# Value products of token tiles 3, 4 and 5 ahead of the turned ones, value units ahead of seven block additions, in a sparse-attention decoder layer

## The chip, the cores and the metric

One Trainium2 chip, all 8 NeuronCores, one launch. Each core computes 128 of the 1,024 output rows and needs nothing from the others. The metric is the device time in microseconds (us) of the slowest core.

## What is computed

The reference is one decoder layer over 1,024 tokens of width 1,024: `u @ w_in` gives queries, keys, values and gates of two attention mixers; their outputs are projected, gated and merged; then a layer norm, a squared-ReLU MLP of width 4,096 and a second norm. The part that the change touches is this:

```python
q_a, kc, vc, ks, vs, kw, vw, g_a, q_b, k_b, v_b, gate_a, gate_b = jnp.split(u @ w_in, split_offsets(), axis=-1)
...
def compress_blocks(blocks, pos, w1, w2):
    h = jax.nn.gelu(jnp.einsum('bclgd,ldf->bcgf', blocks + pos[:, None, :], w1))
    return jnp.einsum('bcgf,fd->bcgd', h, w2)
```

`kc` and `vc` are cut into overlapping blocks of 32 tokens, a position embedding is added, and a small MLP compresses each block. `vs`, `vw` and `v_b` are the values of the selected blocks, of the window of 512 and of the window of 128.

## The kernel before, in words

**Precision.** Every float32 product is made of three matmuls of fp32r halves: high by high, high by low, low by high. ScalarE (ACT) writes the high part of a tensor with a copy, VectorE (DVE) the low part with a subtraction. For the weights these are `split` on both engines (lines 732 and 966), half a unit at a time. The weights come as 65 units; `v0` and `v1` are the two value units (4 row tiles of 408 columns each, 408 being three kinds of values and the gates), `q0` to `q3` the query units before them, `cmp_w1_0` to `cmp_w1_3` the four units of the compression MLP after them. SyncE loads each unit when the products of the unit that held its buffer are done.

**Engines.** Each engine has its instructions in an order written out by hand up to the compression MLP; from there a planner's list (`ORDER`) sets the order for the attention. Both kernels have the same list. Engines wait on semaphores, and a wait holds up all that is queued behind it on its engine.

**The stretch around the change.** On TensorE (PE): the queries (`q0` to `q3`); the values of token tiles 0 to 2 in turned form, weights stationary and 384 tokens moving (24 matmuls, semaphore `vt_done`); then six groups in the list `VALUES`: tile 3, tile 4, the turned group (three transposes of `vt_rows`, line 1369), and tiles 5, 6 and 7, each of the tiles with 24 matmuls (256, 256, 256, 384 and 408 columns). After tile 3 the swa queries are transposed, after the turned group the nsa queries (line 1346, four transposes each). Then `hidden_piece` begins: 24 matmuls for each of the four `cmp_w1` units.

On DVE, from the low parts of `q3` on: `blocks(0)` adds the position embedding to the key blocks (four instructions, line 1002), low parts of `v0`, of the swa keys (974), of `v1`, then `blocks(1)` for the value blocks (four more), `blocks_low(0)` (`cx_lo`, 1008), low parts of `cmp_w1_0`, of the swa queries (984), of value group 0 (992), `blocks_low(1)`, groups 1 and 2, nsa queries, groups 3, 4 and 5. Then DVE waits for `t_slc_ready`, makes `t_cmp` (1043) and the gate correction (1049), and goes on with the low parts of `cmp_w1_1`, `cmp_w1_2` and so on.

On GpSimd (POOL): when the nsa queries are transposed (`q_turned` at 2), it issues the load of the key positions into `t_slc` (line 678), subtracts the query position (681), masks with an affine select (683, which sets `t_slc_ready`), and derives `t_swa` (686) and, after DVE's `t_cmp`, the compressed table (689).

**What guards what.** Turned values are written to PSUM bank 0, which `kc` holds until `blocks(0)` has read it (`cx_ready` at 4); tile 5 goes to bank 2, which `vc` holds until `blocks(1)` has (`cx_ready` at 8). The swa queries are transposed into the bank of the swa keys, so PE waits for their low parts. Tile 7 goes to bank 1 when the low part of the turned group is out of it. Tile 7's first 12 matmuls free `v0`, its last `v1`.

Of the kernel before, what the change touches and what calls it, by code (L numbers as in the profile page):

```python
# [27 lines left out]
P = 128  # L28
# [4 lines left out]
KV = 2  # L33
# [251 lines left out]
def layer(nc, x_t, x_own, key_token, query_token, weights, cmp_w2, cmp_pos, sinks, ln, out):  # L285
# [116 lines left out]
    IDLE_BANK = 7  # L402

    VT_BANK = 0
    VALUES = [((3,), 5), ((4,), 6), ((0, 1, 2), 1), ((5,), 2), ((6,), 0), ((7,), 1)]
    TURNED_GROUP = [blocks[0] for blocks, _ in VALUES].index(0)
    Y_BANK, MT_BANK = (0, 2), 4
    HT_BANK, UP_BANK, UT_BANK = (0, 1, 4, 5), (2, 3), (4, 5)
# [124 lines left out]
    def hi_of(n):  # L533
        return unit(w_hi, HI_SLOT, n)
# [183 lines left out]
    def _(act):  # L718
# [57 lines left out]
        split(U["v1"])  # L776
        act.wait_ge(unit_done, U["q3"] + 1)
        act.activation(q_rows[:, 1, :], ps[:, Q_BANK[1], :], ACT.Copy).then_inc(q_copied[1], 1)
        blocks_high(0)
        split(U["cmp_w1_0"])  # L780

        act.wait_ge(vt_done, 1)
        act.activation(vt_rows[:, :], ps[:, VT_BANK, 0:TURNED_TOKENS], ACT.Copy).then_inc(vt_copied, 1)
        queries_high("swa")
        for group in range(len(VALUES)):
            if group == 3:
                queries_high("nsa")
            if group == 1:
                blocks_high(1)
            if group == len(VALUES) - 1:  # L790

                act.wait_ge(unit_done, U["v1"] + 1)
                act.activation(gate[:, :], ps[:, VALUES[group][1], 3 * KVW:VALUE_COLS], ACT.Sigmoid).then_inc(gate_ready, 1)
            values_high(group)
# [162 lines left out]
    def _(dve):  # L957
# [34 lines left out]
            dve.tensor_tensor(v_all[:, slots, HEAD_DIM:2 * HEAD_DIM], found, v_all[:, slots, 0:HEAD_DIM],  # L992
                              ALU.subtract).then_inc(v_lo_ready, 1)

        def blocks(kind):

            dve.wait_ge(pos_in, 16)
            dve.wait_ge(edge_ready, kind + 1)
            for g in range(KV):
                for parity in range(2):  # L1000
                    rows = slice(parity * HEAD_DIM, (parity + 1) * HEAD_DIM)
                    dve.tensor_tensor(cx_raw[kind][rows, :, g * CB:(g + 1) * CB - 1], block_tokens(kind, g, parity),  # L1002
                                      pos_t[rows, kind, :].unsqueeze(2).to_broadcast([HEAD_DIM, CT, CB - 1]),
                                      ALU.add).then_inc(cx_ready, 1)

        def blocks_low(kind):
            dve.wait_ge(cx_hi_ready, kind + 1)
# [16 lines left out]
        for name in ("q0", "q1", "q2", "q3"):  # L1024
            split(U[name])
        dve.wait_ge(unit_done, U["kb"])
        blocks(0)
        split(U["v0"])
        keys_low("swa", KB_BANK)
        split(U["v1"])  # L1030
        blocks(1)
        blocks_low(0)
        split(U["cmp_w1_0"])
        queries_low("swa")
        for group in range(len(VALUES)):
            if group == 3:
                queries_low("nsa")
            if group == 1:
                blocks_low(1)
            values_low(group)  # L1040

# [229 lines left out]
    def _(pe):  # L1271
# [76 lines left out]


        pe.wait_ge(ident_ready, 1)  # L1350
        pe.wait_ge(cx_ready, 2 * KV)
        for k in range(KT):
            n, t = U["v0"] + k // (KT // 2), k % (KT // 2)
            weights_ready(n, t)
            done = product([ps[:, VT_BANK, 0:TURNED_TOKENS]], hi_of(n)[:, t, 0:P], lo_of(n)[:, t, 0:P],
                           [xh[:, k, 0:TURNED_TOKENS]], [xl[:, k, 0:TURNED_TOKENS]], k == 0, k == KT - 1)
        done.then_inc(vt_done, 1)

        for group, (blocks, bank) in enumerate(VALUES):
            if group < 2:  # L1360
                pe.wait_ge(q_copied[group], 1)
            elif group == TURNED_GROUP + 1:
                pe.wait_ge(cx_ready, 2 * 2 * KV)
            elif group == TURNED_GROUP + 3:
                pe.wait_ge(v_lo_ready, TURNED_GROUP + 1)
            if group == TURNED_GROUP:
                pe.wait_ge(vt_copied, 1)
                for b in blocks:
                    done = pe.transpose(ps[:, bank, b * P:(b + 1) * P], vt_rows[:, b * P:(b + 1) * P], ident[:, :])
                done.then_inc(v_done, 1)  # L1370
                turn_queries("nsa")
                continue
            b, = blocks
            cols = VALUE_COLS if b == KB - 1 else KVW * VALUE_KINDS[b]
            tokens = slice(b * P, (b + 1) * P)
            for k in range(KT):
                n, t = U["v0"] + k // (KT // 2), k % (KT // 2)
                done = product([ps[:, bank, 0:cols]], xh[:, k, tokens], xl[:, k, tokens], [hi_of(n)[:, t, 0:cols]],
                               [lo_of(n)[:, t, 0:cols]], k == 0, k == KT - 1)
                if b == KB - 1 and t == KT // 2 - 1:  # L1380
                    done.then_inc(unit_done, 1)
            if b < KB - 1:
                done.then_inc(v_done, 1)
            if group == 0:
                pe.wait_ge(k_lo_ready["swa"], 2 * KV)
                turn_queries("swa")

        def project_window_keys():
            pe.wait_ge(v_lo_ready, TURNED_GROUP + 2)
            project_keys(U["kw"], [ps[:, KW_BANK + half, 0:WIN_KEYS // 2] for half in range(2)], WIN0,  # L1390
                         WIN_KEYS // 2).then_inc(unit_done, 1)

# [385 lines left out]
```

## Time and profile before

| what | value |
|---|---|
| median of 3 runs | 305.37 us (305.23 to 306.53) |
| the profiled execution's own time | 305.96 us |
| its span on the slowest core (core 6) | 304.2 us |
| spans of the eight cores | 300.2 to 304.2 us |
| PE busy | 288.4 us (95%) |
| DVE busy | 248.9 us (82%) |
| ACT busy | 211.4 us (69%) |
| POOL busy | 45.9 us (15%) |

A span runs from a core's first to its last instruction; the time holds 1.76 us beside it. Times in rows are us from the start of the core's span. PE, ACT, DVE, POOL are TensorE, ScalarE, VectorE, GpSimd. An operand is written as output<-inputs. A merged row gives its start, its length and the number of instructions; what stands in square brackets is the engine's idle time ahead of the row and who ended it.

### The profile page before, as it was taken

What the parts mean: (1) busy time and instruction counts of PE and PEld (TensorE: products, weight loads), DVE (VectorE), ACT (ScalarE), POOL (GpSimd) and SP (SyncE); (2) the same over time, 40 slices, a digit from 0 to 9 for tenths busy, and PEclk for the clock granted to TensorE, in tenths of its full rate; (3) what the DMA queues carried; (4) which work ended last, traced back from release to release, by engine and by line L of the source; (5) the groups of instructions that cost most, each with busy time, mean ns of one, the idle gap of its engine ahead of it and who ended that gap; (6) DMA issues with size and microseconds to landing.
All of it is one profiled execution on the core that took longest, in us unless ns stands there. A gap on an engine that the chain in (4) does not pass through costs nothing.

```text
span 304.2 us, 4130 instructions; the slowest of 8 cores (300.2 to 304.2 us)
## 1 busy us (share of the span) xinstructions
PE 288.4 (95%) x1466; PEld 236.4 (78%) x1466; DVE 248.9 (82%) x375; ACT 211.4 (69%) x329; POOL 45.9 (15%) x55
## 2 busy tenths in 40 slices
PE   7899996999999999999999999989999999999990
PEld 3488885999999887688787876658788888888880
DVE  2387859996986969999996996478899879779695
ACT  3465577374777688998799983506899779779430
POOL 4003000027011510692545000000000000000000
PEclk9999997999999999999999999999999999999998
DMA  6999699023694048404565999999999999999001
GB/s 141 303 334 302 252 282 331 33 69 115 203 331 183 0 180 334 181 0 140 200 214 180 291 319 350 314 342 346 330 348 324 319 318 324 343 333 375 31 2 69
DMA packets 14949, 71.37 MB, mean 235 GB/s; under 512 B 1424, under 2 KB 1696, under 8 KB 8528
## 3 DMA queue, kind: packets, MB, share of 16 engines
q1 hardware_dynamic: 14624, 70.36, 69.5%
q0 software_dynamic: 304, 0.74, 0.9%
q8 instruction: 12, 0.20, 0.3%
q14 instruction: 9, 0.07, 0.1%
HBM read 70.57 MB, written 0.52 MB: 234 GB/s over the span
## 4 chain that ended last, share of the span: by engine, by line
PE 71%; DVE 18%; DMA 5%; issue 2%; ACT 1%; POOL 1%; SPq 0%; DVEq 0%
PE ps L1276 46%; PE ps L1324 7%; PE ps L1599 5%; DVE w_lo L966 4%; PE ps L1477 3%; DVE cx_raw L1002 3%; PE ps L1464 3%; DMA x_raw<-x_t 3%; PE ps L1449 2%; DMA w_raw<-w_q 2%; DVE pt_lo L1108 2%; DVE p_wc L1092 2%; DVE cx_lo L1008 1%; PE ps L1651 1%; PE ps L1673 1%
## 5 line engine op out<-in xcount | busy, mean ns | idle before, releaser
L966 DVE TENSOR_TENSOR w_lo<-w_raw,w_hi 128x1024 fp32r<-128x1024 f32 (+3 forms) x122 | 133.4, 1145 | 12.0 <-ACT w_hi L732 11.4
L732 ACT ACTIVATE w_hi<-w_raw 128x1024 fp32r<-128x1024 f32 (+3 forms) x122 | 113.0, 982 | 13.0 <-DMA w_raw<-w_q 7.5
L1276 PE MATMUL ps<-w_hi,u_hi 128*128 128x512 f32 (+1 forms) x68 | 25.8, 379 | 0.0
L1276 PE MATMUL ps<-w_hi,u_lo 128*128 128x512 f32 (+1 forms) x68 | 25.6, 377 | 0.0
L1276 PE MATMUL ps<-w_lo,u_hi 128*128 128x512 f32 (+1 forms) x68 | 25.6, 377 | 0.0
L1108 DVE TENSOR_TENSOR pt_lo<-ps,pt_hi 128x512 fp32r<-128x512 f32 (+1 forms) x32 | 21.2, 683 | 2.8 <-ACT pt_hi L832 2.6
L1276 PE MATMUL ps<-w_hi,turned_hi 128*128 128x512 f32 x56 | 22.5, 402 | 0.0
L1276 PE MATMUL ps<-w_hi,turned_lo 128*128 128x512 f32 x56 | 21.9, 391 | 0.0
L1276 PE MATMUL ps<-w_lo,turned_hi 128*128 128x512 f32 x56 | 21.8, 390 | 0.0
L832 ACT ACTIVATE pt_hi<-ps 128x512 fp32r<-128x512 f32 (+1 forms) x32 | 18.1, 595 | 1.9 <-PE ps L1464 1.7
L1276 PE MATMUL ps<-w_hi,xh 128*128 128x256 f32 (+3 forms) x56 | 18.7, 335 | 0.1
L1276 PE MATMUL ps<-w_hi,xl 128*128 128x256 f32 (+3 forms) x56 | 18.5, 330 | 0.0
L1276 PE MATMUL ps<-w_lo,xh 128*128 128x256 f32 (+3 forms) x56 | 18.5, 330 | 0.0
L1276 PE MATMUL ps<-xh,w_hi 128*128 128x320 f32 (+3 forms) x48 | 15.8, 356 | 2.7 <-DVE w_lo L966 2.7
L1017 DVE TENSOR_TENSOR xl<-x_raw,xh 128x1024 fp32r<-128x1024 f32 (+1 forms) x9 | 10.0, 1107 | 8.8 <-ACT xh L768 8.6
L709 POOL TENSOR_SCALAR p_wc<-p_wc,row_s,gate 128x640 f32<-128x640 f32 (+1 forms) x16 | 15.9, 1009 | 6.1 <-DVE row_s L1103 6.1
L1276 PE MATMUL ps<-xl,w_hi 128*128 128x320 f32 (+3 forms) x48 | 15.4, 348 | 0.0
L1276 PE MATMUL ps<-xh,w_lo 128*128 128x320 f32 (+3 forms) x48 | 15.4, 347 | 0.0
L768 ACT ACTIVATE xh<-x_raw 128x1024 fp32r<-128x1024 f32 (+1 forms) x9 | 8.7, 966 | 9.0 <-DMA x_raw<-x_t 9.0
L1276 PEld LDWEIGHTS ps<-w_hi,u_hi 128*128 128x128 f32 x68 | 12.8, 188 | 2.6 <-issue 0.3
L1276 PEld LDWEIGHTS ps<-w_hi,u_lo 128*128 128x128 f32 x68 | 12.8, 188 | 2.4
L1276 PEld LDWEIGHTS ps<-w_lo,u_hi 128*128 128x128 f32 x68 | 12.8, 188 | 2.3
(198 smaller groups left out, 657.7 us busy)
## 6 DMA issues: line engine op xcount, KB each, us to landing
w_raw<-w_up SPq DMA_DIRECT2D x16, 1024.0 KB, 20.0
w_raw<-w_down SPq DMA_DIRECT2D x16, 1024.0 KB, 22.0
w_raw<-w_gate SPq DMA_DIRECT2D x8, 1024.0 KB, 6.9
w_raw<-w_q SPq DMA_DIRECT2D x4, 1024.0 KB, 8.0
w_raw<-w_cmp_w SPq DMA_DIRECT2D x4, 1024.0 KB, 8.1
w_raw<-w_branch SPq DMA_DIRECT2D x4, 1024.0 KB, 5.8
w_raw<-w_out SPq DMA_DIRECT2D x4, 1024.0 KB, 14.1
x_raw<-x_t SPq DMA_DIRECT2D x7, 512.0 KB, 11.9
```

The source lines that it names most:

```text
L709: pool.tensor_scalar(row, row, row_s[:, c:c + 1], 1.0 if what == "swa" else gate[:, column:column + 1], ALU.mult, ALU.mult).then_inc(probs ...
L732: act.activation(hi_of(n)[:, tiles], unit(w_raw, RAW_SLOT, n)[:, tiles], ACT.Copy).then_inc(w_hi_ready, 1)
L832: act.activation(pt_hi[t % PT_RING][0:rows, :, :], ps[0:rows, T_BANKS[t % 2], :].rearrange("p (r q) -> p r q", r=R), ACT.Copy).then_inc(pt ...
L966: dve.tensor_tensor(lo_of(n)[:, tiles], unit(w_raw, RAW_SLOT, n)[:, tiles], hi_of(n)[:, tiles], ALU.subtract).then_inc(w_lo_ready, 1)
L1002: dve.tensor_tensor(cx_raw[kind][rows, :, g * CB:(g + 1) * CB - 1], block_tokens(kind, g, parity), pos_t[rows, kind, :].unsqueeze(2).to_br ...
L1017: dve.tensor_tensor(xl[:, k, cols], x_raw[:, k, cols], xh[:, k, cols], ALU.subtract).then_inc(xl_ready, 1)
L1108: dve.tensor_tensor(pt_lo[t % PT_RING][0:rows, :, :], ps[0:rows, T_BANKS[t % 2], :].rearrange("p (r q) -> p r q", r=R), pt_hi[t % PT_RING] ...
L1276: done = pe.matmul(to, stat, moving[columns], start=first and n == 0, stop=last and n == 2)
L1324: done = pe.matmul(to, (hi_of if hi_w else lo_of)(n)[:, t, columns], (xh if hi_x else xl)[:, k, c], start=k == 0 and hi_w and hi_x, stop=k ...
L1464: done = pe.transpose(ps[0:rows, T_BANKS[t % 2], r * P:(r + 1) * P], probs(u)[:, r, at:at + rows], ident[:, :])
L1477: done = pe.matmul(ps[:, OUT_BANK, :], value_block(u, i)[0:rows], pt[t % PT_RING][0:rows, :, :].rearrange("p r q -> p (r q)"), start=first ...
L1599: done = pe.matmul(sum_part(i), turned[:, k, :], raw_of(n)[:, t, SUM_PARTS[i]], start=k == 0, stop=k == KT - 1)
```

## The change

It reorders. No instruction is added or taken away, and no buffer moves. On PE the groups of tile 3 and tile 4 come first, right behind the queries, then the turned values, then tile 5, then the transposes of the turned group and of the nsa queries, then tiles 6 and 7. `VALUES` has tile 5 as its group 2 and the turned group as group 3. On DVE one of the eight block additions stays ahead of `v0`; `v1` follows `v0` at once, then the swa keys, and the other seven additions. `blocks_low(0)`, `cmp_w1_0` and `blocks_low(1)` go in between later value groups. ACT follows: `blocks_high(0)` behind group 0, the copy of the turned values and `blocks_high(1)` ahead of group 2, the nsa queries behind the turned group. The window keys' wait keeps its meaning (group 2's low part, as tile 5 now is).

```diff
--- before.py
+++ after.py
@@ -402,7 +402,7 @@
     IDLE_BANK = 7
 
     VT_BANK = 0
-    VALUES = [((3,), 5), ((4,), 6), ((0, 1, 2), 1), ((5,), 2), ((6,), 0), ((7,), 1)]
+    VALUES = [((3,), 5), ((4,), 6), ((5,), 2), ((0, 1, 2), 1), ((6,), 0), ((7,), 1)]
     TURNED_GROUP = [blocks[0] for blocks, _ in VALUES].index(0)
     Y_BANK, MT_BANK = (0, 2), 4
     HT_BANK, UP_BANK, UT_BANK = (0, 1, 4, 5), (2, 3), (4, 5)
@@ -776,17 +776,17 @@
         split(U["v1"])
         act.wait_ge(unit_done, U["q3"] + 1)
         act.activation(q_rows[:, 1, :], ps[:, Q_BANK[1], :], ACT.Copy).then_inc(q_copied[1], 1)
-        blocks_high(0)
         split(U["cmp_w1_0"])
-
-        act.wait_ge(vt_done, 1)
-        act.activation(vt_rows[:, :], ps[:, VT_BANK, 0:TURNED_TOKENS], ACT.Copy).then_inc(vt_copied, 1)
         queries_high("swa")
         for group in range(len(VALUES)):
-            if group == 3:
+            if group == 1:
+                blocks_high(0)
+            if group == 2:
+                act.wait_ge(vt_done, 1)
+                act.activation(vt_rows[:, :], ps[:, VT_BANK, 0:TURNED_TOKENS], ACT.Copy).then_inc(vt_copied, 1)
+                blocks_high(1)
+            if group == TURNED_GROUP + 1:
                 queries_high("nsa")
-            if group == 1:
-                blocks_high(1)
             if group == len(VALUES) - 1:
 
                 act.wait_ge(unit_done, U["v1"] + 1)
@@ -992,16 +992,16 @@
             dve.tensor_tensor(v_all[:, slots, HEAD_DIM:2 * HEAD_DIM], found, v_all[:, slots, 0:HEAD_DIM],
                               ALU.subtract).then_inc(v_lo_ready, 1)
 
-        def blocks(kind):
+        def blocks(kind, parts=range(2 * KV)):
 
             dve.wait_ge(pos_in, 16)
             dve.wait_ge(edge_ready, kind + 1)
-            for g in range(KV):
-                for parity in range(2):
-                    rows = slice(parity * HEAD_DIM, (parity + 1) * HEAD_DIM)
-                    dve.tensor_tensor(cx_raw[kind][rows, :, g * CB:(g + 1) * CB - 1], block_tokens(kind, g, parity),
-                                      pos_t[rows, kind, :].unsqueeze(2).to_broadcast([HEAD_DIM, CT, CB - 1]),
-                                      ALU.add).then_inc(cx_ready, 1)
+            for part in parts:
+                g, parity = divmod(part, 2)
+                rows = slice(parity * HEAD_DIM, (parity + 1) * HEAD_DIM)
+                dve.tensor_tensor(cx_raw[kind][rows, :, g * CB:(g + 1) * CB - 1], block_tokens(kind, g, parity),
+                                  pos_t[rows, kind, :].unsqueeze(2).to_broadcast([HEAD_DIM, CT, CB - 1]),
+                                  ALU.add).then_inc(cx_ready, 1)
 
         def blocks_low(kind):
             dve.wait_ge(cx_hi_ready, kind + 1)
@@ -1024,18 +1024,20 @@
         for name in ("q0", "q1", "q2", "q3"):
             split(U[name])
         dve.wait_ge(unit_done, U["kb"])
-        blocks(0)
+        blocks(0, (0,))
         split(U["v0"])
+        split(U["v1"])
         keys_low("swa", KB_BANK)
-        split(U["v1"])
+        blocks(0, (1, 2, 3))
         blocks(1)
-        blocks_low(0)
-        split(U["cmp_w1_0"])
         queries_low("swa")
         for group in range(len(VALUES)):
-            if group == 3:
+            if group == 2:
+                blocks_low(0)
+            if group == TURNED_GROUP + 1:
+                split(U["cmp_w1_0"])
                 queries_low("nsa")
-            if group == 1:
+            if group == TURNED_GROUP + 2:
                 blocks_low(1)
             values_low(group)
 
@@ -1348,20 +1350,23 @@
 
 
         pe.wait_ge(ident_ready, 1)
-        pe.wait_ge(cx_ready, 2 * KV)
-        for k in range(KT):
-            n, t = U["v0"] + k // (KT // 2), k % (KT // 2)
-            weights_ready(n, t)
-            done = product([ps[:, VT_BANK, 0:TURNED_TOKENS]], hi_of(n)[:, t, 0:P], lo_of(n)[:, t, 0:P],
-                           [xh[:, k, 0:TURNED_TOKENS]], [xl[:, k, 0:TURNED_TOKENS]], k == 0, k == KT - 1)
-        done.then_inc(vt_done, 1)
+
+        def project_turned_values():
+            pe.wait_ge(cx_ready, 2 * KV)
+            for k in range(KT):
+                n, t = U["v0"] + k // (KT // 2), k % (KT // 2)
+                weights_ready(n, t)
+                done = product([ps[:, VT_BANK, 0:TURNED_TOKENS]], hi_of(n)[:, t, 0:P], lo_of(n)[:, t, 0:P],
+                               [xh[:, k, 0:TURNED_TOKENS]], [xl[:, k, 0:TURNED_TOKENS]], k == 0, k == KT - 1)
+            done.then_inc(vt_done, 1)
 
         for group, (blocks, bank) in enumerate(VALUES):
             if group < 2:
                 pe.wait_ge(q_copied[group], 1)
-            elif group == TURNED_GROUP + 1:
+            elif group == 2:
+                project_turned_values()
                 pe.wait_ge(cx_ready, 2 * 2 * KV)
-            elif group == TURNED_GROUP + 3:
+            elif group == TURNED_GROUP + 2:
                 pe.wait_ge(v_lo_ready, TURNED_GROUP + 1)
             if group == TURNED_GROUP:
                 pe.wait_ge(vt_copied, 1)
@@ -1375,6 +1380,8 @@
             tokens = slice(b * P, (b + 1) * P)
             for k in range(KT):
                 n, t = U["v0"] + k // (KT // 2), k % (KT // 2)
+                if group == 0:
+                    weights_ready(n, t)
                 done = product([ps[:, bank, 0:cols]], xh[:, k, tokens], xl[:, k, tokens], [hi_of(n)[:, t, 0:cols]],
                                [lo_of(n)[:, t, 0:cols]], k == 0, k == KT - 1)
                 if b == KB - 1 and t == KT // 2 - 1:
@@ -1386,7 +1393,7 @@
                 turn_queries("swa")
 
         def project_window_keys():
-            pe.wait_ge(v_lo_ready, TURNED_GROUP + 2)
+            pe.wait_ge(v_lo_ready, TURNED_GROUP)
             project_keys(U["kw"], [ps[:, KW_BANK + half, 0:WIN_KEYS // 2] for half in range(2)], WIN0,
                          WIN_KEYS // 2).then_inc(unit_done, 1)
```

## Rows read from the trace of the kernel before

**Rows 1.** Spans of the cores and their mean granted TensorE clock.
```profile
core 1: 300.2 us, clock 0.995
core 6: 304.2 us, clock 0.991
```
**Rows 2.** Timeline of DVE, core 6: start us, us, engine, line, operation.
```profile
43.33 4.90 DVE L1002 TENSOR_TENSOR cx_raw<-ps,pos_t 64x1008 f32<-64x1008 f32 x4
48.27 1.93 DVE L966 TENSOR_TENSOR w_lo<-w_raw,w_hi 128x816 fp32r<-128x816 f32 x2
...
58.94 2.29 DVE L1008 TENSOR_TENSOR cx_lo<-cx_raw,cx_hi 128x2048 fp32r<-128x2048 f32 x1
...
63.54 2.53 DVE L984 SCALAR_TENSOR_TENSOR q_st_swa<-ps,q_st_swa 64x128 fp32r<-64x128 f32 x8
...
66.44 2.28 DVE L1008 TENSOR_TENSOR cx_lo<-cx_raw,cx_hi 128x2048 fp32r<-128x2048 f32 x1
...
69.55 2.53 DVE L984 SCALAR_TENSOR_TENSOR q_st_nsa<-ps,q_st_nsa 64x128 fp32r<-64x128 f32 x8
...
74.96 0.56 DVE L992 TENSOR_TENSOR v_all<-ps,v_all 128x384 fp32r<-128x384 f32 x1 [1.96 <-ACT v_all L756]
75.43 0.21 DVE L1043 TENSOR_SCALAR t_cmp<-t_slc 128x64 f32<-128x64 f32 x1
...
75.91 9.42 DVE L966 TENSOR_TENSOR w_lo<-w_raw,w_hi 128x1024 fp32r<-128x1024 f32 x10
```
**Rows 3.** The same timeline on core 1.
```profile
39.47 4.91 DVE L1002 TENSOR_TENSOR cx_raw<-ps,pos_t 64x1008 f32<-64x1008 f32 x4
...
71.58 0.21 DVE L1043 TENSOR_SCALAR t_cmp<-t_slc 128x64 f32<-128x64 f32 x1
```
**Rows 4.** Stretches of core 6: busy per engine (instructions), then clock, DMA share, GB/s.
```profile
46.70:49.40 2.70, 0.03 (x1) 0.01 (x1) 2.64 (x4) 2.22 (x3) 0.00 (x0) 0.98 1.02 340
49.40:50.40 1.00, 0.98 (x3) 1.00 (x4) 0.97 (x2) 1.00 (x2) 0.00 (x0) 0.50 0.98 352
...
52.40:53.40 1.00, 1.00 (x6) 0.84 (x6) 1.00 (x2) 0.00 (x0) 0.00 (x0) 0.83 0.89 328
```
**Rows 5.** Timeline of ACT, core 6.
```profile
45.65 1.65 ACT L732 ACTIVATE w_hi<-w_raw 128x816 fp32r<-128x816 f32 x2
```
**Rows 6.** Timeline of PE, core 6: single matmuls and the transposes.
```profile
55.30 0.28 PE L1276 MATMUL ps<-w_hi,xh 128*128 128x256 f32 x1
...
58.15 0.60 PE L1346 MATMUL ps<-ident,q_rows 128*128 128x128 f32 x4
...
61.78 0.60 PE L1346 MATMUL ps<-ident,q_rows 128*128 128x128 f32 x4
```
**Rows 7.** The chain that ended last, core 6: start us, us, what.
```profile
69.57 7.62 PE ps L1276 x48
...
77.28 8.87 PE ps L1276 x72
```
**Rows 8.** Timeline of POOL, core 6.
```profile
62.69 0.56 POOL L678 DMA_DIRECT2D t_slc<-key_token  x1 [34.57 <-PE ps L1346]
66.78 5.52 POOL L681 TENSOR_SCALAR t_slc<-t_slc,query 128x1024 f32<-128x1024 f32 x1 [3.54 <-DMA t_slc<-key_token]
72.45 1.04 POOL L683 TENSOR_SCALAR_AFFINE_SELECT t_slc<-t_slc 128x1024 f32<-128x1024 f32 x1
...
86.47 0.72 POOL L697 TENSOR_SCALAR_AFFINE_SELECT t_win<-t_slc 128x640 f32<-128x640 f32 x1
...
100.28 2.95 POOL L709 TENSOR_SCALAR p_swa<-p_swa,row_s 128x256 f32<-128x256 f32 x2 [6.40 <-DVE row_s L1103]
```
**Rows 9.** Line 709 on POOL, all of its p_swa: ns min/median/max, first and last start.
```profile
L709 POOL TENSOR_SCALAR p_swa<-p_swa,row_s x8: 477/482/2491, 92.9 to 113.1; 128x256 f32<-128x256 f32 x8
```
**Rows 10.** DVE timeline of core 6 beside two of those POOL rows.
```profile
86.94 0.80 DVE L1053 TENSOR_TENSOR g_t<-g_in 128x512 f32<-128x512 f32 x1
...
100.16 2.34 DVE L966 TENSOR_TENSOR w_lo<-w_raw,w_hi 128x1024 fp32r<-128x1024 f32 x2
```

## The prediction

> **What bounds the kernel now.** I read the spans first, then DVE, then PE and POOL. The cores end at different times: core 6 after 304.2 us, core 1 after 300.2 [rows 1]. In DVE's timeline core 6 starts its block additions at 43.33 and `t_cmp` at 75.43, 32.10 us later [rows 2]; core 1 starts them at 39.47 and `t_cmp` at 71.58, 32.11 us later [rows 3]. From `t_cmp` to the end of the span it is 228.77 us on core 6 and 228.62 on core 1 [rows 1 to 3]. So what a core is early or late at the block additions (when the last query unit has landed) it still is at `t_cmp` and at the end. This stretch is DVE's: its order fills it, whatever PE does. The one hole in it is 1.96 us ahead of the last value group's low part, where DVE waits for ACT, ACT for tile 7's matmuls, and these for bank 1, so for DVE itself [rows 2]. And what is won ahead of `t_cmp` should be won at the end, 1 to 1.
>
> PE shows a more striking stall, and it is a lure. From 46.70 to 49.40 it is busy 0.03 us, waiting for the low parts of `v0` behind four block additions; then its granted clock is 0.50, the lower level of 1.2 GHz, until about 52.7 [rows 4]. 2.7 us of idling and some 1.7 us of half speed look like 4.4 us to win. But core 1 needs the same 32.1 us on DVE as core 6, with its PE at mean clock 0.995 against 0.991 [rows 1 to 3].
>
> **The change, part by part, on core 6.** No instruction is added, so durations are those of the rows, and only waits change.
>
> *The units ahead of seven additions.* The first addition ends at 44.55, a quarter of the 4.90 us. `v0`'s low parts take 1.93, to 46.5. `v1`'s low parts need its high parts, which ACT writes from 45.65 to 47.30 [rows 5]; DVE's second half ends near 48.45. Before, DVE was busy through as well, with the same instructions [rows 2]. The keys' low parts and seven additions of 1.22 end where they ended, at 58.9. Cost and gain for DVE: nothing. On the cores where `v1` lands later than DVE comes to it, DVE waits; the early ones lose some of their lead, which the slowest core's time does not show. If the landing is late on the slowest core too, I allow 0.3 us.
>
> *PE behind the queries.* Tile 3 can start at 46.7 with no stall, and the clock need not fall. A group of 256 columns takes 2.85 us (55.30 to 58.15) [rows 6]; by columns, 384 take 4.3 and 408 take 4.6. Tile 3 ends at 49.6; PE waits to 50.3 for the swa keys' low parts; tile 4 ends at 53.5; the third further addition ends at 53.95; the turned values run from 54.0 to 58.3; the last addition ends at 58.94, and tile 5 runs from 59.0 to 61.9. Three waits of 0.4 to 0.7 us replace the stall, all on the same DVE chain. So PE has not gained at all when it comes to the nsa queries' transposes: 62.25 against 61.78 before, 0.47 later [rows 6]. Then it gains: tile 6 to 66.9, tile 7 to 71.5, `cmp_w1_0` to 74.4. Before, tile 7 and `cmp_w1_0` ended at 69.57 + 7.62 = 77.19 [rows 7]. That is 2.8 us, all of which PE can lose at the next wait, for the low part of `cmp_w1_1`.
>
> *DVE's later order.* From 58.94: swa queries (2.53) and groups 0 and 1 to 62.35, `cx_lo` of the keys (2.28) to 64.6, groups 2 and 3 to 65.5, `cmp_w1_0` (2.34 for a pair) to 67.85, nsa queries (2.53) to 70.4, group 4 to 70.9, second `cx_lo` to 73.1, group 5 to 73.5 [rows 2, 10]. The producers are ahead of it: PE's tile 5 is done at 61.9 and wanted at 64.6, tile 6 at 66.9 and wanted at 70.4, tile 7 at 71.5, through ACT by 72.2, and wanted at 73.1. The hole of 1.96 us closes; 75.43 - 1.96 = 73.47 agrees. If that were all, the end would come 1.9 us earlier.
>
> *What is late next: POOL.* `t_cmp` also waits for `t_slc_ready`, and no earlier low part can pass it. POOL's chain starts at the nsa queries' transposes, which come 0.47 us later, not earlier. Before: the load's issue at 62.69, the subtraction from 66.78 for 5.52 us, the select from 72.45 to 73.49 [rows 8]. That was 1.94 us before DVE came, and it was hidden. The subtraction ended 3.58 us after DVE's `cx_lo` (66.44 + 2.28 = 68.72) [rows 2, 8]. I take the 1.94 us ahead of that as blocked. Elsewhere the same happens: POOL's p_swa of 482 ns median took up to 2491 ns where a `w_lo` pair of 2.34 us ran on DVE [rows 8 to 10], and DVE's `g_t` at 86.94 was stretched to 0.80 while POOL ended a select of 0.72 [rows 8, 10]. The nsa queries' low parts, each with one input in PSUM, took 2.53 us beside the subtraction, just as long as the swa ones without it, so these two do not disturb each other [rows 2].
>
> Now the load lands near 67.25; DVE's `cmp_w1_0` pair runs to 67.85; the subtraction then needs 3.58, to 71.4. DVE wants its second `cx_lo` at 70.9, waits 0.5 us, and runs it to 73.6. POOL's select (1.04) stands behind it and ends at 74.7. `t_cmp` starts at 74.75 and not 73.5: of the 1.96 us, 0.68 is left. The Trainium skill, page SBUF — State Buffer, section Who interferes with whom, says that a DVE instruction with two SBUF inputs and a GpSimd instruction that reads SBUF exclude each other for the whole instruction; that speaks against this change, and by it the time would be the same 0.68 us below before, the rows above agreeing.
>
> The price of the select beside `cx_lo` is not shown by any row. Bounds: it runs beside it at no cost (`t_cmp` at 74.0 after DVE's own 0.5 us of delay, gain 1.4) or the subtraction too is unhindered and cheap (gain 1.9); at the other end, POOL gets nothing done but in the short value groups and ends past 75.4, gain 0 or a loss of 0.3. I take 0.7, since both instructions read and write SBUF as the delayed ones in rows 8 to 10 do.
>
> *The rest.* DVE's first half of `cmp_w1_1` is done 0.48 + 1.17 us after `t_cmp` starts, at 76.4 (75.91 + 1.2 = 77.1 before) [rows 2], and PE resumes at 76.45 instead of 77.28 [rows 7]. From there the order is the same. The loads of `cmp_w1_3`, `kw` and `ks` are released by PE's progress, 2 to 3 us earlier, and cannot be late. **Sum:** 305.96 - 0.7 = 305.3 for an execution like the profiled one; that one stands 0.6 above the median of 305.37, so 304.7.
>
> **Rivals.** *POOL does not bind* (the select runs beside `cx_lo`, or the subtraction is short): 1.4 to 1.9 us, 303.5 to 304.0. For it: the select was never seen beside a two-input instruction. Against: rows 8 to 10. *POOL comes at 75.4 or later*: the hole stays, only with another name; 305.4. For it: the 3.58 us may be work that DVE's other instructions slow down, and there are more of them now.
>
> *Slower: the clock falls.* With `cmp_w1_0` done at 74.4 and work again at 76.45, PE idles 2.0 us in one piece, at a place where it is the bound afterwards. On core 6 an idle stretch of 2.7 us was followed by clock 0.50 for some 3.3 us [rows 4]. There PE had slack; here it has none, as DVE makes a half unit in 1.17 us and PE needs 1.4. Price 3.3/2 = 1.65: with the gain of 0.7 this ends 0.95 us slower than before, at 306.3; with no gain at 307.0. All eight cores would have the gap, and one is enough. It decides where the gap comes near those 2.7 us; 2.0 are forecast, and what POOL is later than 74.75 makes it longer. The skill's page TensorE: Matmul & The Clock Gate, section Part 1: The HAM clock gate, says the gate passes half the pulses after idling; the 0.50 agrees. *The change moves nothing on the bound*: PE's stall goes and nothing else does; 305.4, counted with the second rival.
>
> **How the numbers follow.** POOL binds in part (gain 0.3 to 1.1, 304.3 to 305.1): 0.5. POOL does not bind: 0.2. No gain (305.1 to 305.7): 0.14. Clock falls (306.0 to 307.1): 0.16. 0.5% of 305.37 is 1.5 us, about what a measurement of this kernel can tell from no change. Faster by more needs the first rival near its floor: 0.2. Slower by more needs the fall without the gain: 0.09. The rest, 0.71, is within it. The range from 303.3 to 306.6 leaves out the worse half of the clock's case and little else.
>
> **What would show it.** Right: no PE idle at 46.7 and clock 1.00 there; DVE without a hole up to the second `cx_lo`; this one starting or stretched 0.5 us late; POOL's select ending about 74.7 with DVE idle ahead of `t_cmp`; a PE gap of some 2 us behind `cmp_w1_0`; from `t_cmp` to the end 228.7 us again. Wrong: `t_cmp` right behind group 5 near 73.5, or the last 228.7 us changed, or a clock of 0.50 after 76.

## The result, and the profile after

The changed kernel takes 305.11 us (median of 21 runs) where the kernel before takes 306.48 (21 runs): ratio 0.9959, 95% interval 0.9944 to 0.9973, so 0.8 to 1.7 us less. Forecast: 0.7 less. Two of the 21 runs of either kernel took 329 to 340 us, those of the changed one with a die at a lower clock; the ratio leaves them out. A second measurement (last experiment but one) gave 0.993 (0.9909 to 0.995), 2.1 us less. The two intervals overlap only a little; two measurements of one kernel can differ by 0.003, and no smaller difference below is read as one.

Spans after, of the slowest core and of the fastest:

```profile
core 1: 303.2 us, clock 0.995
...
core 6: 299.0 us, clock 0.995
```

DVE's timeline after, on core 1, now the slowest (it answers to [rows 2]):

```profile
42.90 1.19 DVE L1002 TENSOR_TENSOR cx_raw<-ps,pos_t 64x1008 f32<-64x1008 f32 x1
44.72 1.93 DVE L966 TENSOR_TENSOR w_lo<-w_raw,w_hi 128x816 fp32r<-128x816 f32 x2 [0.63 <-ACT w_hi L732]
47.40 1.93 DVE L966 TENSOR_TENSOR w_lo<-w_raw,w_hi 128x816 fp32r<-128x816 f32 x2 [0.75 <-ACT w_hi L732]
...
71.36 2.28 DVE L1008 TENSOR_TENSOR cx_lo<-cx_raw,cx_hi 128x2048 fp32r<-128x2048 f32 x1
73.56 0.55 DVE L992 TENSOR_TENSOR v_all<-ps,v_all 128x384 fp32r<-128x384 f32 x1
74.58 0.22 DVE L1045 TENSOR_SCALAR t_cmp<-t_slc 128x64 f32<-128x64 f32 x1 [0.47 <-POOL t_slc L683]
```

The hole of 1.96 us ahead of the last value group is gone. Three waits stand in its place: 0.63 for the high parts of `v0`, 0.75 for those of `v1`, 0.47 for POOL. From 42.90 to 74.58 it is 31.68 us, without the waits for `v0` and `v1` 30.30; before it was 32.10 [rows 2]. Against core 6 before, the slowest then, core 1 starts its additions 0.43 us earlier (42.90, 43.33) and needs 0.42 less to `t_cmp`; with 0.15 behind it that is the 1.0 us between the spans (304.2, 303.2). From `t_cmp` to the end of the span it is 303.2 - 74.58 = 228.62 us. Core 6 begins its additions at 39.94, waits 0.20 for `v1`, and reaches `t_cmp` here:

```profile
43.17 1.93 DVE L966 TENSOR_TENSOR w_lo<-w_raw,w_hi 128x816 fp32r<-128x816 f32 x2 [0.20 <-ACT w_hi L732]
...
70.35 0.22 DVE L1045 TENSOR_SCALAR t_cmp<-t_slc 128x64 f32<-128x64 f32 x1 [0.47 <-POOL t_slc L683]
```

299.0 - 70.35 = 228.65. Before: 228.77 and 228.62.

POOL after, core 1 (it answers to [rows 8]):

```profile
68.57 3.71 POOL L681 TENSOR_SCALAR t_slc<-t_slc,query 128x1024 f32<-128x1024 f32 x1 [4.11 <-DMA t_slc<-key_token]
72.43 2.11 POOL L683 TENSOR_SCALAR_AFFINE_SELECT t_slc<-t_slc 128x1024 f32<-128x1024 f32 x1
```

The subtraction runs to 72.28, and DVE's second `cx_lo`, begun at 71.36, takes 2.28 us as ever: they overlap by 0.92 us and neither loses. The select takes 2.11 for 1.04 and ends at 74.54, 0.90 behind the end of `cx_lo`. On the eight cores it takes 1.04 to 2.53, the more the earlier it begins beside `cx_lo`, and DVE waits 0.47 us for it on seven of them. On core 4 the wait is 1.22: there the key positions land late, the subtraction begins at 68.39, and the select has its plain 1.04.

PE's waits from 42 to 82 us, core 1 (us in total, times, longest), and then the busy time of the five engines, the clock behind them:

```profile
PE ps L1278 <- DVE w_lo L966: 1.4, 2, 1.2
PE ps L1348 <- DVE k_lo_swa L974: 0.7, 1, 0.7
PE ps L1278 <- DVE cx_raw L1002: 0.7, 2, 0.5
```
```profile
75.00:76.00 1.00, 0.17 (x2) 0.00 (x0) 1.00 (x2) 1.00 (x2) 1.00 (x2) 1.00 0.93 311
76.00:77.00 1.00, 0.62 (x5) 0.65 (x6) 1.00 (x2) 1.00 (x2) 0.34 (x1) 1.00 1.09 389
```

The stall of 2.7 us [rows 4] is gone, and the gap behind `cmp_w1_0` is 1.2 us at clock 1.00. It is 1.2 on seven cores and 2.0 on core 4, all at 1.00.

The chain that ended last, core 1, now begins its stretch with a transfer, not with DVE:

```profile
38.70 7.76 DMA w_raw<-w_v
...
46.48 0.90 ACT w_hi L732
...
47.40 0.82 DVE w_lo L966
```

So on this core the landing of `v1` sets the time. From the start of `v1`'s low parts to the end it is 303.2 - 47.40 = 255.80 us on core 1 and 299.0 - 43.17 = 255.83 on core 6. On the eight cores it is 255.80 to 256.21, but for core 4 (256.69, with its longer wait for POOL). This distance leaves out how early a core began, and experiments 4, 5 and 9 are read by it. It compares two kernels only where DVE waited for `v1` in both: where it did not wait, an edit ahead of `v1` moves the start of the distance and not the end.

### The profile page after: what moved, and what is told of

Its sections match the earlier page's. It is cut to its first block, busy times and chain, and to the rows that moved or that the text cites. A ratio compares the mean times of both kernels' runs of the same rounds, so it can differ in the third digit from the quotient of the medians.

```text
span 303.2 us, 4132 instructions; the slowest of 8 cores (299.0 to 303.2 us)
## 1 busy us (share of the span) xinstructions
PE 289.0 (95%) x1466; PEld 236.3 (78%) x1466; DVE 249.1 (82%) x375; ACT 212.1 (70%) x329; POOL 45.9 (15%) x55
## 4 chain that ended last, share of the span: by engine, by line
PE 74%; DVE 14%; DMA 6%; POOL 3%; issue 2%; ACT 1%; DVEq 0%; SPq 0%; POOLq 0%
PE ps L1278 46%; PE ps L1326 8%; PE ps L1606 5%; PE ps L1484 3%; PE ps L1471 3%; DVE cx_raw L1002 3%; DMA w_raw<-w_v 3%; DVE w_lo L966 2%; PE ps L1456 2%; DVE pt_lo L1110 2%; DVE p_wc L1094 2%; DMA x_raw<-x_t 2%; DMA t_slc<-key_token 1%; POOL t_slc L681 1%; PE ps L1658 1%
## 5 line engine op out<-in xcount | busy, mean ns | idle before, releaser
L1278 PE MATMUL ps<-xh,w_hi 128*128 128x320 f32 (+3 forms) x48 | 15.0, 339 | 0.2 <-DVE cx_raw L1002 0.2
```

The source lines that it names most:

```text
L1278: done = pe.matmul(to, stat, moving[columns], start=first and n == 0, stop=last and n == 2)
```

## The experiments

Edits are against the changed kernel unless said. Ratios are to the kernel before, measured beside it; the change gave 0.9959 and 0.993. A distance is that from the start of `v1`'s low parts to the end.

**1. The early half alone.** PE's turned values behind tile 4 and one addition ahead of `v0` and `v1`, as changed; group order and DVE's later order as before.

```diff
-    VALUES = [((3,), 5), ((4,), 6), ((5,), 2), ((0, 1, 2), 1), ((6,), 0), ((7,), 1)]
+    VALUES = [((3,), 5), ((4,), 6), ((0, 1, 2), 1), ((5,), 2), ((6,), 0), ((7,), 1)]
+        blocks_low(0)
+        split(U["cmp_w1_0"])
         queries_low("swa")
...
+            elif group == TURNED_GROUP + 1:
                 pe.wait_ge(cx_ready, 2 * 2 * KV)
```

> The early half of the change alone: value units ahead of seven block additions, tiles 3 and 4 ahead of the turned values on TensorE; VALUES and VectorE's later order stay as before. Theory (both halves are needed, the hole of 1.96 us closes only when VectorE takes the turned group's low part out of bank 1 earlier): TensorE has no stall at 46.7 us, but tile 7 still waits for VectorE until about 69.5, the hole ahead of the last value group is again about 2 us, and the time is that of the kernel before within 0.3 us (ratio 0.999 to 1.002). Rival (TensorE's stall and its half-speed stretch were the bound): the early half alone brings nearly all of the gain, 1.2 us or more, ratio 0.996 or less.

Measured: 307.77 us, ratio 1.0073 (1.0054 to 1.0091): slower, which neither expected case had. DVE on core 0 (span 305.6), then PE's longest wait there, then PE's stretches:

```profile
65.56 3.08 DVE L1008 TENSOR_TENSOR cx_lo<-cx_raw,cx_hi 128x2048 fp32r<-128x2048 f32 x1
...
76.42 0.56 DVE L992 TENSOR_TENSOR v_all<-ps,v_all 128x384 fp32r<-128x384 f32 x1 [3.50 <-ACT v_all L756]
76.89 0.20 DVE L1044 TENSOR_SCALAR t_cmp<-t_slc 128x64 f32<-128x64 f32 x1
```
```profile
PE ps L1277 <- DVE v_all L992: 3.3, 1, 3.3
```
```profile
69.00:70.00 1.00, 0.51 (x2) 0.49 (x3) 0.94 (x3) 0.00 (x0) 0.85 (x2) 0.86 0.00 0
70.00:71.00 1.00, 1.00 (x5) 0.98 (x4) 0.91 (x4) 0.00 (x0) 0.68 (x2) 0.50 0.06 16
...
72.00:73.00 1.00, 1.00 (x5) 0.98 (x4) 0.89 (x2) 0.00 (x0) 0.00 (x0) 0.50 0.00 0
73.00:74.00 1.00, 1.00 (x7) 1.00 (x6) 0.00 (x0) 0.00 (x0) 0.00 (x0) 0.93 0.00 0
```

PE comes early to tile 7 and waits 3.3 us for bank 1; then the granted clock is 0.50, so 1.2 GHz, for over three us, and tile 7's values come late: the hole is 3.50 instead of 1.96. The wait is 2.5 us on six cores. On two of these (core 5, span 301.5, and core 3) the clock did not fall and the hole is 1.96 and 1.98; on the other four it fell and the hole is 3.3 to 3.5. So the length of the wait alone does not tell whether the clock falls.

**2. The same with PE kept busy.** Against run 1: twelve idle matmuls of 512 columns ahead of that wait.

```diff
             elif group == TURNED_GROUP + 3:
+                for _ in range(12):
+                    pe.matmul(ps[:, 3, :], idle[:, 0:P], idle[:, :], start=True, stop=True)
```

> The early half alone once more, with twelve idle matmuls of 512 columns into a free bank ahead of tile 7's wait, inside the gap of 3.3 us in which TensorE waited for VectorE there. Theory (the early half is 0.7% slower only because the clock falls in this gap and tile 7 then takes 6.3 us and not 4.6): the clock stays at 1.00, tile 7 takes 4.6 us again, and the time comes back by 1.6 us, ratio 1.001 to 1.003. Rival (the early half is slower for VectorE's sake, by the second cx_lo stretched from 2.28 to 3.08 us, and by v1's late landing): the ratio stays at 1.006 or more.

Measured: 305.56 us, ratio 1.0003 (0.9969 to 1.0037). DVE, core 5, the slowest (303.5):

```profile
74.23 0.56 DVE L992 TENSOR_TENSOR v_all<-ps,v_all 128x384 fp32r<-128x384 f32 x1 [1.96 <-ACT v_all L756]
```

PE's wait there is 0.7, the hole is 1.96 again, and cores' mean clocks are 0.991 to 0.997, against 0.984 to 0.994 in run 1. So the loss of run 1 is the clock's, and the early half without it shows no gain.

**3. The late half alone**, against the kernel before:

```diff
         blocks_low(0)
-        split(U["cmp_w1_0"])
         queries_low("swa")
         for group in range(len(VALUES)):
             if group == 3:
+                split(U["cmp_w1_0"])
                 queries_low("nsa")
-            if group == 1:
+            if group == 5:
                 blocks_low(1)
```

> The late half alone, on VectorE only: cmp_w1_0 and the second cx_lo behind later value groups, everything else as before. Theory: the hole stays, as TensorE, late by its stall and half speed, ends tile 7 only 0.25 us earlier (69.27 instead of 69.57 for its start); ratio 0.998 to 1.000. Rival (VectorE's own order made the hole and TensorE's stall did not matter): the hole closes with this half alone and the gain is 1.2 us or more, ratio 0.996 or less.

Measured: 305.07 us, ratio 0.9992 (0.9969 to 1.0015). DVE, core 4, the slowest (303.1), and PE's waits there:

```profile
42.56 4.91 DVE L1002 TENSOR_TENSOR cx_raw<-ps,pos_t 64x1008 f32<-64x1008 f32 x4
...
73.86 0.56 DVE L992 TENSOR_TENSOR v_all<-ps,v_all 128x384 fp32r<-128x384 f32 x1 [1.62 <-ACT v_all L756]
74.33 0.21 DVE L1043 TENSOR_SCALAR t_cmp<-t_slc 128x64 f32<-128x64 f32 x1
```
```profile
PE ps L1276 <- DVE w_lo L966: 2.6, 1, 2.6
```

PE has no wait left but the stall of 2.6 us at `v0`, with clock 0.50 behind it, and DVE still waits 1.62 us for tile 7: PE is late now for its own reasons. 74.33 - 42.56 = 31.77 against 32.10 before. On core 5, where PE waited 1.9 us in two pieces and the clock stayed at 1.00, the hole is 1.55, so it is not the fall of the clock that keeps it. The kernel before shows why so little is won. On its core 6 PE idled 0.14 us between tile 6 and tile 7, no more:

```profile
69.00:70.00 1.00, 0.86 (x5) 0.54 (x4) 0.94 (x4) 0.52 (x2) 1.00 (x1) 1.00 0.00 0
```

PE's own order and DVE's release of bank 1 came to tile 7 within 0.14 us of each other. Take away either limit and the other holds; only both halves together close the hole.

**4. `t_cmp` and the gate correction behind ten split parts**, so that DVE does not wait for POOL.

```diff
         for kind, n in ORDER["dve"]:
+            if (kind, n) == ("maxima", 0):
+                absent_and_gate()
```

> The changed kernel with t_cmp and the gate correction moved behind the ten split parts, where VectorE idles 1.2 us anyway. Theory (VectorE's wait of 0.47 us for GpSimd's select is on the path): the wait and the two small instructions, 0.45 us, leave the path, TensorE's gap behind cmp_w1_0 shrinks from 1.22 us to about 0.3, and the time is 0.9 us below the changed kernel, ratio to the kernel before 0.993. Rival (the gap on TensorE is covered by later slack): no change, ratio 0.996.

Measured: 303.27 us, ratio 0.9926 (0.9906 to 0.9945). Core 0 (span 299.3):

```profile
44.01 1.93 DVE L966 TENSOR_TENSOR w_lo<-w_raw,w_hi 128x816 fp32r<-128x816 f32 x2 [0.70 <-ACT w_hi L732]
...
70.65 9.88 DVE L966 TENSOR_TENSOR w_lo<-w_raw,w_hi 128x1024 fp32r<-128x1024 f32 x10
80.46 0.21 DVE L1046 TENSOR_SCALAR t_cmp<-t_slc 128x64 f32<-128x64 f32 x1
```

299.3 - 44.01 = 255.29 against 255.80: the wait for POOL was worth 0.5 us. The eight cores have 255.17 to 255.53 (the slowest, core 1, 255.29), where the changed kernel measured again (run 11) has 255.79 to 256.20, so no core of one reaches the other.

**5. Two additions ahead of `v0`.**

```diff
-        blocks(0, (0,))
+        blocks(0, (0, 1))
```

Behind the keys two are left, not three.

> The changed kernel with two block additions ahead of v0's low parts and not one. Theory (on the slowest cores the landing of v0 and v1 has become the limit: VectorE waited 0.63 and 0.75 us for their high parts on core 1): the second addition fills the first of these waits and less is left behind v1, so the slowest cores gain up to 1.2 us, 0.6 to 1.1 in the time, ratio 0.993; v1's low parts start no later. Rival (VectorE's total work sets the time on the slowest core, as before the change): no change, ratio 0.996, or TensorE's first group starts late and the time grows.

Measured: 303.02 us, ratio 0.9928 (0.9904 to 0.9953). Core 4, the slowest (301.1):

```profile
42.10 2.42 DVE L1002 TENSOR_TENSOR cx_raw<-ps,pos_t 64x1008 f32<-64x1008 f32 x2
44.56 3.76 DVE L966 TENSOR_TENSOR w_lo<-w_raw,w_hi 128x816 fp32r<-128x816 f32 x4
```

No wait for `v1` on this core, so the distance says nothing here; from the first addition to the end it is 301.1 - 42.10 = 259.00, against 299.0 - 39.94 = 259.06 on core 6 of the change, which hardly waited for `v1` either. On a core where the weights land in time the edit is worth nothing. Where DVE does wait for `v1`, as on cores 1, 5 and 6 (1.13, 1.32 and 0.39 us), the distance is 255.25, 255.04 and 254.68, so 0.5 to 1.1 less than 255.80: an addition of 1.2 us less stands behind the landing. The gain is that of the cores with a late landing, which in the change are the slowest.

**6. Both edits.**

> The changed kernel with both: two block additions ahead of v0's low parts, and t_cmp with the gate correction behind the ten split parts. Theory (two separate waits on VectorE's one chain, each worth about 1 us): the gains add, ratio to the kernel before 0.989 to 0.991 (each alone gave 0.993, the change alone 0.996). Rival (both shorten the same slack): no better than one, ratio 0.993.

Measured: 302.65 us, ratio 0.9885 (0.9861 to 0.9909). Core 0, the slowest (300.5), has no wait on DVE from 42.25 to the end of the ten split parts. From there to the end it is 300.5 - 42.25 = 258.25; the change needs 303.2 - 42.90 = 260.30 on its core 1, of which 1.38 are waits for `v0` and `v1`, and 259.06 on its core 6. So 0.8 us are won on a core where the weights land in time; the rest of the 2.05 is how late they landed on core 1.

**7. The deferral in the kernel before**, with no other edit.

> The kernel before, with only t_cmp and the gate correction moved behind the ten split parts. Theory (before the change GpSimd was in time by 1.9 us, and TensorE ended cmp_w1_0 at 77.0, when the low part of cmp_w1_1 was just ready at 77.1): next to no gain, 0.1 us, ratio 0.999 to 1.001. Rival (the two small instructions and what they wait for cost 0.5 to 0.9 us wherever VectorE's chain is the bound): ratio 0.997 to 0.998.

Measured: 305.54 us, ratio 0.9992 (0.9964 to 1.002). Nothing, since there DVE does not wait for POOL. One core of this run shows what PE's stall can cost in the old order. On core 4 the clock was 0.50 from 49 to 55.7 us, twice as long as on core 6 before, and the hole is that of run 1:

```profile
54.00:55.00 1.00, 1.00 (x5) 1.00 (x4) 0.97 (x2) 0.00 (x0) 0.00 (x0) 0.50 0.00 0
```
```profile
74.67 0.56 DVE L992 TENSOR_TENSOR v_all<-ps,v_all 128x384 fp32r<-128x384 f32 x1 [3.52 <-ACT v_all L756]
```

From its first addition to the end it needs 262.32 us; its other cores need 260.8 to 261.2, and the deferral does not touch what stands ahead of the hole.

**8. A delay ahead of `t_cmp`**: six memsets of DVE in a chain.

```diff
         dve.wait_ge(t_slc_ready, 1)
+        for i in range(6):
+            dve.wait_ge(padded, i)
+            dve.memset(idle[:, :], 0.0).then_inc(padded, 1)
```

> The changed kernel with six memsets of a spent buffer on VectorE, one after the other, between its wait for t_slc and t_cmp, some 1.5 us in all. Theory (from t_cmp on every delay is carried to the end 1 to 1): the time grows by what the memsets take, ratio to the kernel before 1.000 to 1.002 if the clock stays. TensorE's gap behind cmp_w1_0 grows from 1.22 to about 2.7 us; theory of the falling clock: where it falls behind this gap, 1.6 us more are lost and the ratio is 1.006. Rival (slack takes it up): ratio 0.996 to 0.998.

Measured: 308.19 us, ratio 1.0067 (1.004 to 1.0094). Core 1 (307.4), DVE, PE's wait, PE's stretches:

```profile
75.29 2.23 DVE L1048 MEMSET idle<- 128x256 uint32 x6 [0.55 <-POOL t_slc L684]
77.44 0.13 DVE L1049 TENSOR_SCALAR t_cmp<-t_slc 128x64 f32<-128x64 f32 x1
```
```profile
PE ps L1282 <- DVE w_lo L967: 3.2, 1, 3.2
```
```profile
79.00:80.00 1.00, 1.00 (x6) 1.00 (x7) 1.00 (x2) 0.22 (x1) 0.00 (x0) 0.66 0.00 0
80.00:81.00 1.00, 1.00 (x7) 1.00 (x7) 1.00 (x1) 0.00 (x0) 0.00 (x0) 0.50 0.00 0
81.00:82.00 1.00, 1.00 (x6) 1.00 (x6) 1.00 (x2) 0.00 (x0) 0.00 (x0) 0.50 0.00 0
82.00:83.00 1.00, 1.00 (x8) 1.00 (x7) 1.00 (x2) 0.00 (x0) 0.00 (x0) 0.63 0.00 0
```

The memsets were longer than I had set out (2.2 us, not 1.5), and PE's gap came to 3.2. 307.4 - 77.44 = 229.96: behind `t_cmp` it is 1.3 us longer than in the change. That is what shows of the clock's price: the four rows lack 0.34, 0.50, 0.50 and 0.37 of a microsecond, 1.7 in all. On the seven cores where the clock fell this part is 229.94 to 231.25, 1.3 to 2.6 us longer than the 228.65 of the change. Core 6 had the same gap of 3.2 us on PE and kept its clock:

```profile
73.94 0.13 DVE L1049 TENSOR_SCALAR t_cmp<-t_slc 128x64 f32<-128x64 f32 x1
```
```profile
76.00:77.00 1.00, 1.00 (x11) 1.00 (x10) 1.00 (x2) 0.00 (x0) 0.00 (x0) 1.00 0.08 33
```

There it is 302.5 - 73.94 = 228.56 from `t_cmp` to the end, as in the change. Its `v1` pair starts at 44.52, so its distance is 257.98 against 255.83: 2.15 us more, and the delay itself is 77.44 - 75.29 = 2.15. This core, without the clock's price, is the evidence that what is lost ahead of `t_cmp` is lost at the end, 1 to 1. By the ratios the whole kernel stands 0.0108 and 0.0137 above the change, 3.3 and 4.2 us. This is the slower rival of the prediction: gaps of 1.2 and 2.0 us left the clock at 1.00 in the change, and one of 3.2 us did so here on core 6 only.

**9. The select away from `cx_lo`**: the second `blocks_low(1)` behind two split parts of `cmp_w1_1`.

```diff
-            if group == TURNED_GROUP + 2:
-                blocks_low(1)
...
+            if (kind, n) == ("split_low", 2):
+                blocks_low(1)
```

> The changed kernel with VectorE's second cx_lo behind the low parts of cmp_w1_1's first half and second half, so that it no longer runs beside GpSimd's select. Theory (the select and a VectorE instruction with two SBUF inputs exclude each other): the select takes 1.04 us and not 2.1, t_slc is ready 1.1 us earlier, and VectorE comes to t_cmp earlier; the cx_lo then stands ahead of cmp_w1_2 and TensorE may wait there up to 1 us, so the time is within 0.5 us of the changed kernel, ratio 0.995 to 0.998. Rival (the select was slow for another reason): it still takes 1.9 to 2.5 us.

Measured: 304.98 us, ratio 0.999 (0.9968 to 1.0011). POOL and DVE on core 1 (301.3):

```profile
65.26 3.71 POOL L681 TENSOR_SCALAR t_slc<-t_slc,query 128x1024 f32<-128x1024 f32 x1 [3.81 <-DMA t_slc<-key_token]
69.12 1.04 POOL L683 TENSOR_SCALAR_AFFINE_SELECT t_slc<-t_slc 128x1024 f32<-128x1024 f32 x1
```
```profile
44.39 1.93 DVE L966 TENSOR_TENSOR w_lo<-w_raw,w_hi 128x816 fp32r<-128x816 f32 x2 [1.92 <-ACT w_hi L732]
...
69.91 0.56 DVE L992 TENSOR_TENSOR v_all<-ps,v_all 128x384 fp32r<-128x384 f32 x1 [1.48 <-ACT v_all L756]
```

The select takes its 1.04 us, on all eight cores, and does not hold up `t_cmp` here; but the 2.28 us of `cx_lo` had covered the end of tile 7, and a hole of 1.48 is back. 301.3 - 44.39 = 256.91, so 1.1 us more than the change. The eight cores have 256.35 to 256.91, 0.5 to 1.1 more, and the ratio misses the expected 0.995 to 0.998.

**10. Three additions ahead, with the deferral.**

> As the kernel with both, but three block additions ahead of v0's low parts. Theory (with two of them VectorE's waits for v0 and v1 are all but gone, so the third only moves the low parts of v0 later): VectorE's chain is the same within 0.2 us, TensorE's first group starts up to 1 us late, without reaching the end; ratio 0.988 to 0.990, no better than two. Rival (v1's landing still holds VectorE up on the slowest cores): another 0.5 us or more, ratio 0.987 or less.

Measured: 303.34 us, ratio 0.9929 (0.9907 to 0.9951). Core 6, the slowest (301.4): PE waits 0.4 us for `v0` and 0.8 for the keys, and DVE has a hole again:

```profile
72.13 0.56 DVE L992 TENSOR_TENSOR v_all<-ps,v_all 128x384 fp32r<-128x384 f32 x1 [0.62 <-ACT v_all L756]
73.08 9.42 DVE L966 TENSOR_TENSOR w_lo<-w_raw,w_hi 128x1024 fp32r<-128x1024 f32 x10 [0.39 <-ACT w_hi L732]
```

Its additions began at 42.32, and 301.4 - 42.32 = 259.08, 0.8 more than run 6; the expected 0.988 to 0.990 is missed. No core waits for `v1` any more, but every core has the hole, and the slowest core of run 6 did not wait for `v1` either. Of one, two and three, two is the best by these traces.

**11. The changed kernel again**, unedited, beside runs 9 and 10.

> The changed kernel itself, unedited, beside the others of this call. Every theory: the ratio of the first measurement again, 0.994 to 0.998.

Measured: 303.40 us, ratio 0.993 (0.9909 to 0.995), just below what was expected. So runs 4 and 5 are not told from the change by their ratios (0.9926, 0.9928); only their traces show the 0.5 us, and the 0.5 to 1.1 on cores with a late landing. The last core to start `v1`'s low parts does so at 45.67 here and at 47.40 in the first profile, and the longest spans are 301.6 and 303.2: most of what parts the two measurements is when `v1` landed.

**12. Run 6 again.**

> The same kernel as the one with two additions ahead and the compressed table behind the ten split parts, measured a second time, since the change itself gave 0.9959 and then 0.993. If the two further edits really add to the change, the ratio is 0.987 to 0.990 again, its interval below the 0.993 of the change's second measurement, and spans are 298 to 301; on the slowest core no wait of DVE for v1's low parts above 0.3 us and none for POOL ahead of the split parts. If the first measurement was a lucky one, the ratio is 0.992 to 0.994 and the two edits are worth nothing that can be measured.

Measured: 302.75 us, ratio 0.9916 (0.9891 to 0.9941): between the two cases that I had set out. The two pairs of medians (302.65 and 302.75, the change 305.11 and 303.40) and the traces (no wait left on DVE on the slowest core) make it the best version here, by about 1 us; but 0.9916 against 0.993 does not settle it.

## Why the prediction was right, and where it was not

**The bound: right for core 6, too general for all.** DVE's order from the additions to `t_cmp` set the end on every core of the profile before, and 228.6 us follow; core 6 of run 8 shows the 1 to 1. After the change it is the landing of `v1` on cores 0, 1, 2 and 7, among them the slowest. **The hole: right.** It closed, by 1.96 us, once tile 7 came in time.

**PE's stall "is a lure": half wrong.** Taking it away alone gains nothing (runs 1, 2), but with it in place next to nothing is gained either (run 3). The prediction says that PE had slack behind the stall. By the row at 69.00 in run 3 it was 0.14 us at tile 7: PE and DVE were level there. The equal 32.1 us of core 1 and core 6 showed what bound the old order, and I read it as what would bind the new one. "Whatever PE does" also fails for the old order itself: where the clock stayed low until 55.7 (core 4 of run 7) the stall cost 1.5 us at the end.

This bears on the gain. In the four measurements of the kernel before that stand beside the experiments, the slowest core had a mean clock of 0.990 or less in 37 of 70 executions, and their medians lie 0.3 to 1.5 us above those of the others; with the changed kernel it was 1 of 25. In the second measurement the kernel before has 305.45 in all and 304.96 without these, so some 0.5 of the 2.1 us may be clock falls that the change removed. That is read from mean clocks and one trace, not shown by an experiment.

**The failed term: POOL against the second `cx_lo`.** The subtraction behaved as forecast: on core 6 it ended 3.58 us behind the end of the `w_lo` pair; on core 1, where its data came last, it took 3.71, and run 9 has 3.71 on a core where `w_lo` was just done as well. So 5.52 in [rows 8] was 1.94 of blocking and 3.58 of work. But `cx_lo` was not held up for 0.5 us; it began at once, beside the subtraction. The last section shows why: the subtraction holds a `cx_lo` up only in its own first 0.97 us, and in the change `cx_lo` came 0.9 to 3.4 us behind its start. The select stood behind `cx_lo` as forecast, ending 0.90 us after it where 1.04 was put down. So DVE's wait for POOL is 0.47 us on seven cores and 1.2 on core 4, where I had 1.25 in all (`t_cmp` at 74.75 and not 73.5). Taken from the additions to `t_cmp`, without the waits for `v0` and `v1`, the gain is 32.10 - 30.30 = 1.80, not 0.68. The hole less POOL's wait makes 1.49 of it (1.96 - 0.47); the last 0.3 us are spread over the seams between instructions, and I did not trace them. That is the size that the first rival (1.4 to 1.9) had, though its mechanism, a select that is not hindered, came in full on core 4 alone.

**The under-sized term: `v1`.** I let the units ahead of the additions cost 0.3 at most. On core 1, now the slowest, DVE waits 0.63 us for the high parts of `v0` and 0.75 for those of `v1`, as ACT waits for a load that lands at 46.46; had `v0` been there, the wait for `v1` would have been 1.38. The chain of core 1 starts at that landing. Core 0 waits 2.31 in all. This takes back 1.38 of the 1.80 on core 1; how late the load lands differs from core to core and from run to run (run 11), and with it the gain (1.25 and 2.1 us by the two ratios). I took the landing from core 6 alone, where ACT wrote these high parts from 45.65 [rows 5].

**PE.** No stall, clock 1.00, short waits of 0.7, 0.5 and 0.2 us (0.4 to 0.7 forecast) and one more of 0.2 for low parts: right but for the last. The gap behind `cmp_w1_0` was forecast at 2.0 and is 1.2 (2.0 on core 4), and the clock stayed up. **The slower rival** did not come but is real: runs 1 and 8 have it, and run 2 takes it away. Its price was 1.65 in the prediction; run 8 shows 1.3 to 2.6 at the end of the span, run 1's hole 1.54 (3.50 - 1.96).

So the time, 304.7 for 305.11, is met with an understated gain: 0.7 forecast against 1.25, on a kernel before that measured 306.48 beside it and not 305.37. That the figure is so near is luck in part: POOL's term was put 0.8 us too high and the weights' landing 1.1 too low on core 1, and the two errors nearly cancel there.

## What to carry to other kernels

Where a buffer is released and wanted at nearly the same time (here within 0.14 us), two chains are level, and a change to one of them alone gains next to nothing. Read the idle time at the meeting point before calling either a lure. One profile may also miss what a stall costs in other executions. Read the landing of a load on all cores before putting its consumer ahead of work that needs nothing; the slowest core of the changed kernel need not be that of the kernel before. And put what waits for a third engine (here the 0.2 us of `t_cmp`) behind work that does not.

## What was unexpected of the hardware

**GpSimd's subtraction shuts DVE out only in its first 0.97 us.** When a two-input DVE instruction is first, POOL gets nothing: the subtraction ended 3.58 us behind a two-input DVE instruction on core 6 before [rows 2, 8] and on core 6 after, and the select ends 0.90 us behind the `cx_lo` that it met. When POOL is first, it depends on how soon DVE comes. On core 5 of run 2 and on core 4 of the change:

```profile
64.75 3.70 POOL L681 TENSOR_SCALAR t_slc<-t_slc,query 128x1024 f32<-128x1024 f32 x1 [5.45 <-DMA t_slc<-key_token]
...
64.83 3.17 DVE L1008 TENSOR_TENSOR cx_lo<-cx_raw,cx_hi 128x2048 fp32r<-128x2048 f32 x1
```
```profile
68.39 3.71 POOL L681 TENSOR_SCALAR t_slc<-t_slc,query 128x1024 f32<-128x1024 f32 x1 [6.00 <-DMA t_slc<-key_token]
...
69.29 2.35 DVE L1008 TENSOR_TENSOR cx_lo<-cx_raw,cx_hi 128x2048 fp32r<-128x2048 f32 x1
```

`cx_lo` takes 2.28 us alone. Begun 0.08 us after the subtraction it takes 3.17, 0.17 after it 3.08 (run 1), 0.48 after it 2.77, 0.90 after it 2.35: distance and excess add up to 0.97 (0.96 to 0.98) in all nine cases, from four kernels, in which `cx_lo` began that soon. Begun 0.99 us after it or later, even with all of its 2.28 us beside the subtraction (core 5 of run 1), it takes 2.28. So the two exclude each other fully for 0.97 us, and for the other 2.7 us of the subtraction not at all. What POOL does in the two parts no run shows.

The Trainium skill, page SBUF — State Buffer, section Who interferes with whom, makes the shared port pair an exclusive lock between the two. These rows agree for a DVE instruction that is first, and for the first 0.97 us of a GpSimd one that is; for the rest of its 3.71 us they do not.

**The clock.** The same idle time is followed by either level. A wait of 2.5 us in run 1 left full speed on cores 3 and 5 and was followed by 0.50 on cores 1, 2, 6 and 7; one of 3.2 us in run 8 left it on core 6 and not on the others. The stalls of 2.7 and 2.6 us at `v0` were followed by 0.50; the gaps of 1.2 and 2.0 us in the profile of the changed kernel were not.
